# Moving the window pooling of one layer from VectorE sums to banded matrix products on TensorE

### What does this kernel compute?

```python
POOL_WINDOWS = (2, 4, 8, 16)

def pool_mix(h, w_pool, scale):
    B, T, D = h.shape
    hg = h.reshape(B, T, 4, 256)
    cs = concatenate([zeros, cumsum(hg, axis=1)], axis=1)
    t = jnp.arange(T)
    for g, w in enumerate(POOL_WINDOWS):
        lo = jnp.clip(t - w // 2, 0, T)
        hi = jnp.clip(t - w // 2 + w, 0, T)
        s = cs[:, hi, g] - cs[:, lo, g]
        outs.append(s / (hi - lo) - hg[:, :, g])
    pooled = jnp.stack(outs, axis=2)
    y = jnp.einsum('btgc,gcd->btgd', pooled, w_pool).reshape(B, T, D)
    return y * scale

# in each layer i, for the context and for the latents
x = x + g1 * mix(modulate(rms_norm(x), sh1, sc1))
x = x + g2 * conv_ffn(modulate(rms_norm(x), sh2, sc2))
```

### What was edited?

The order of the two linear steps is turned round. TensorE first multiplies the normalised tokens by the group matrices, with the tokens as the left operand: ten strips of 128 tokens by 512 features, in the buffers (`freq`) and in the order of the Fourier layer's first stage. ScalarE and VectorE take each strip as high and low part. Then, for each of the eight chunks of 128 output features, 13 matmuls multiply these token-major strips by banded matrices, which hold the window averages less the identity with the edges included, and leave the result feature-major again. The bands come by one DMA, are rounded by one ScalarE instruction, and GpSimd makes a low part for the context columns and the eight edge columns only. The first half of the layer's norm is made in the tail of the preceding FFN, as for the other mixers, and VectorE makes the scaling of the second half in place of GpSimd. All four group matrices are rounded in that tail. A run of 28 filler matmuls (`keep_busy`) stands before the strips, and the filler before this layer's FFN has 48 in place of 56.

```diff
-IDLE_BEFORE_STATISTICS, IDLE_BEFORE_FFN = 34, {0: 48, 1: 56, 3: 36}
+IDLE_BEFORE_STATISTICS, IDLE_BEFORE_FFN, IDLE_BEFORE_POOL = 34, {0: 48, 1: 48, 3: 36}, 28
...
+        pool_raw = place("pool_raw", [P, GROUPS, POOL_COLS], f32, e_at)
+        pool_hi = place("pool_hi", [P, GROUPS, POOL_COLS], f32r, tables_at + 16 * UNIT)
+        pool_lo = place("pool_lo", [P, GROUPS, P + 2 * REACH], f32r, tables_at + 16 * UNIT + 4 * GROUPS * POOL_COLS)
...
+        def pool_weights(w, g):
+            return w[g // 2][:, 2 * GROUP * (g % 2):2 * GROUP * (g % 2 + 1)]
+        def pool_bank(m):
+            return (sacc[1], acc[0], acc[1])[m % 3]
...
-            def pooling():
...
-                n.chunk += KC
+            def pool_mix():
+                n.chunk += 2 * KC
+                for j in range(GROUPS):
+                    cut(j, n.split + j, pool_weights(w_hi, j), pool_weights(w_lo, j), 2 * GROUP)
+                pool.wait_ge(bands_rounded, 1)
+                for at_, size, to in ((CTX_BAND, P, 0), (FIRST_BAND, REACH, P), (FIRST_BAND - REACH, REACH, P + REACH)):
+                    done = nc.gpsimd.tensor_tensor(pool_lo[:, :, to:to + size], pool_raw[:, :, at_:at_ + size],
+                                                   pool_hi[:, :, at_:at_ + size].bitcast(f32), ALU.subtract)
+                done.then_inc(bands_split, 1)
+                n.split += 4
+                n.unit += 4
+                for j in range(2):
+                    ring(j, n.split + j, pieces=4)
...
             def pool_mix():
-                for j in range(KC):
-                    u = j // 2
-                    pe.wait_ge(unit_done[u], n.unit // SLOTS + 1)
-                    pe.wait_ge(result_taken, n.result - 1 + j)
-                    for k in range(2):
-                        c = 2 * u + k
-                        pe.wait_ge(h_ready, n.chunk + c + 1)
-                        done = product(acc_halves(j % 2), weights(u, 2 * (j % 2) + k),
-                                       token_halves(h_hi[:, c, :], h_lo[:, c, :]), k == 0, k == 1)
+                r0 = n.result
+                keep_busy(sacc[1][:, 1, :], IDLE_BEFORE_POOL)
+                for i, (pair, t) in enumerate(STAGE1_ORDER):
+                    first = 0 if t == 0 else LAT0 + P * (t - 1)
+                    pe.wait_ge(result_taken, r0 + i - 3 if i >= 4 else r0)
+                    for g in range(2):
+                        if t == 0:
+                            wait_unit(n.unit + 2 * pair + g)
+                        for k in range(2):
+                            c = 4 * pair + 2 * g + k
+                            pe.wait_ge(h_ready, n.chunk + (0 if t < 2 else KC) + c + 1)
+                            done = product([strip(i)[:, g * GROUP:(g + 1) * GROUP]],
+                                           [hh[:, c, first:first + P] for hh in (h_hi, h_lo)],
+                                           [[pool_weights(w, 2 * pair + g)[:, k * GROUP:(k + 1) * GROUP]]
+                                            for w in (w_hi, w_lo)], k == 0, k == 1)
                     done.then_inc(result_ready, 1)
-                n.chunk += KC
-                after_project(n, 4)
+                    if i == 1:
+                        second_statistics()
+                n.chunk += 2 * KC
+                pe.wait_ge(bands_split, 1)
+                for m in range(KC):
+                    g, bank = m // 2, pool_bank(m)
+                    if m < 3:
+                        pe.wait_ge(result_taken, r0 + (STAGE1 if m else STAGE1 - 3))
+                    else:
+                        pe.wait_ge(result_taken, r0 + STAGE1 + m - 2)
+                    z_hi, z_lo = ([f[:, t, m * P:(m + 1) * P] for t in range(5)] for f in freq)
+                    band = lambda at_, size: pool_hi[:, g, at_:at_ + size]
+                    edge = lambda at_, size: pool_lo[:, g, at_:at_ + size]
+                    def add(to, size, tokens, bands, first=False, last=False):
+                        return nc.tensor.matmul(bank[:, 1, to:to + size], tokens, bands, start=first, stop=last)
+                    nc.tensor.matmul(bank[:, 0, 0:CTX], z_hi[0], band(CTX_BAND, CTX), start=True, stop=False)
+                    nc.tensor.matmul(bank[:, 0, 0:CTX], z_hi[0], edge(0, CTX), start=False, stop=False)
+                    nc.tensor.matmul(bank[:, 0, 0:CTX], z_lo[0], band(CTX_BAND, CTX), start=False, stop=True)
+                    add(0, SPLIT, z_hi[1], band(FIRST_BAND, SPLIT), first=True)
+                    add(SPLIT, LAT - SPLIT, z_hi[3], band(FIRST_BAND + SPLIT, LAT - SPLIT))
+                    add(0, REACH, z_hi[1], edge(P, REACH))
+                    add(0, P + REACH, z_lo[1], band(FIRST_BAND, P + REACH))
+                    add(2 * P - REACH, BAND, z_lo[3], band(MID_BAND, BAND))
+                    add(P - REACH, BAND, z_hi[2], band(MID_BAND, BAND))
+                    add(P - REACH, BAND, z_lo[2], band(MID_BAND, BAND))
+                    add(LAT - P - REACH, P + REACH, z_hi[4], band(LAST_BAND, P + REACH))
+                    add(LAT - REACH, REACH, z_hi[4], edge(P + REACH, REACH))
+                    add(LAT - P - REACH, P + REACH, z_lo[4], band(LAST_BAND, P + REACH), last=True
+                        ).then_inc(result_ready, 1)
+                n.result = r0 + STAGE1 + KC
+                n.unit += 4
+                n.squared += KC
...
+            def before_pool(u):
+                def following(z):
+                    if 1 <= z <= GROUPS:
+                        g = z - 1
+                        round_unit((u + g) % SLOTS, (u + g) // SLOTS + 1, pool_weights(w_hi, g), 2 * GROUP)
...
-                        if nxt in ("fnet", "mla"):
+                        if nxt is not None:
                             modulated(layer + 1)
-                        project_last(count, (layer + 1, SH1, SC1) if nxt in ("fnet", "mla") else None,
+                        project_last(count, (layer + 1, SH1, SC1) if nxt is not None else None,
                                      {"fnet": before_fnet(u), "mla": before_mixer(u, UNIT),
-                                      "pool": before_mixer(u, 2 * GROUP), None: lambda z: None}[nxt])
+                                      "pool": before_pool(u), None: lambda z: None}[nxt])
...
-                def pooled_hi(c):
...
-                    done.then_inc(h_rounded, 1)
+                r0 = n.result
+                def take_stage1(i):
+                    pair, t = STAGE1_ORDER[i]
+                    take(r0 + i, [(stage1_of(0, t, pair)[0], strip(i))])
+                take_stage1(0)
+                take_stage1(1)
                 root_half(1)
-                pool_norm(layer, pooled_hi)
-                round_pooled(KC - 1)
-                for j in range(KC):
-                    if j % 2 == 1:
-                        u = j // 2 + 2
-                        round_ring(u % SLOTS, n.unit // SLOTS + u // SLOTS + 1, n.result + j + 1,
-                                   2 * GROUP if u < 4 else UNIT)
-                    act.wait_ge(result_taken, n.result + j + 1)
-                    square(x[:, j, :])
-                after_project(n, 4)
+                for c in range(KC):
+                    norm_chunk(layer, SH1, SC1, 1, c)
+                    if c in (0, 2):
+                        take_stage1(2 + c // 2)
+                act.wait_ge(bands_loaded, 16)
+                nc.scalar.activation(pool_hi[:], pool_raw[:], ACT.Copy).then_inc(bands_rounded, 1)
+                for i in range(EARLY_STAGE1, STAGE1):
+                    take_stage1(i)
+                n.result += STAGE1
+                n.unit += 4
+                for m in range(KC):
+                    act.wait_ge(result_taken, n.result + m + 1)
+                    square(x[:, m, :])
+                    if m < 2:
+                        round_ring(m, n.unit // SLOTS + 1, n.result)
+                n.result += KC
+                n.squared += KC
                 second_pair(n.unit, layer)
...
+                    if kind == "pool":
+                        act.dma_start(pool_raw[:], a["bands"]).then_inc(bands_loaded, 16)
...
-                steps = [0]
...
-                step(last)
+                r0 = n.result
                 for z in range(2):
-                    last = nc.vector.tensor_tensor(gate_pool[:, :, z], mod[:, layer % 2, G1:G1 + KC, z],
-                                                   pool_scale, ALU.mult)
-                step(last)
+                    nc.vector.tensor_tensor(gate_pool[:, :, z], mod[:, layer % 2, G1:G1 + KC, z], pool_scale, ALU.mult
+                                            ).then_inc(gate_scaled, 1)
+                def take_stage1(i):
+                    pair, t = STAGE1_ORDER[i]
+                    n.rounded += 1
+                    take(r0 + i, n.rounded, [(stage1_of(1, t, pair)[0], stage1_of(0, t, pair)[0], strip(i))])
+                take_stage1(0)
+                take_stage1(1)
                 recip_half(1)
-                clear_sum()
```

(147 more changed lines are left out.)

### Where does the old version spend its time?

One profiled execution on the slowest core, in us unless ns is written; L12 is line 12 of the kernel. 1 busy time (PEld: TensorE's weight loads), 2 busy tenths in 40 slices (PEclk: granted clock), 3 DMA queues, 4 the chain that ended last, 5 costly groups with the idle time before them and its releaser, 6 DMA issues.

```text
span 2805.1 us, 45983 instructions
## 1 busy us (share of the span) xinstructions
PE 2616.2 (93%) x17507; PEld 2574.2 (92%) x17507; DVE 1606.0 (57%) x2742; ACT 918.2 (33%) x1369; POOL 831.6 (30%) x413
## 2 busy tenths in 40 slices
PE   6899999993899999998998999999999889999998
PEld 6799999993899999987888889999999889999997
DVE  5877567767773665654434346745656775323235
ACT  4133232232432332333332234323323434323232
POOL 0023334444333333412111122333344112333332
PEclk9999999996999999999999999999999899999999
DMA  7534344440142443411111111433434221222222
GB/s 272 195 104 162 123 136 150 150 158 17 61 157 98 135 141 129 165 62 65 46 40 37 38 57 57 143 113 127 142 121 158 83 68 53 73 71 74 75 75 76
DMA packets 84189, 294.96 MB, mean 105 GB/s; under 512 B 9760, under 2 KB 13280, under 8 KB 83808
## 3 DMA queue, kind: packets, MB, share of 16 engines
q1 hardware_dynamic: 77760, 283.15, 29.8%
q10 hardware_dynamic: 6304, 10.05, 1.0%
HBM read 290.23 MB, written 2.93 MB: 105 GB/s over the span
## 4 chain that ended last, share of the span: by engine, by line
PE 69%; DVE 12%; issue 9%; ACT 4%; POOL 3%; DMA 2%; ACTq 0%; SPq 0%; DVEq 0%; POOLq 0%
PE acc L665 65%; PE sacc L665 3%; POOL w_lo L530 2%; DMA raw<-in_stream 2%; DVE x L1980 1%; DVE first_products L2178 1%; DVE products L2022 1%; DVE rows L1856 1%; DVE rows L1849 1%; DVE h_lo L1872 1%; PE sacc L900 1%; DVE pt_lo L1898 1%; DVE rows L2009 1%; ACT w_hi L1233 0%; DVE scratch L2366 0%
## 5 line engine op out<-in xcount | busy, mean ns | idle before, releaser
L530 POOL TENSOR_TENSOR w_lo<-raw,w_hi 128x1024 fp32r<-128x1024 f32 (+3 forms) x317 | 719.1, 2273 | 1775.9 <-ACT w_hi L1233 1775.9
L665 PE MATMUL acc<-h_hi,w_hi 128*128 128x322 f32 x2880 | 904.9, 314 | 67.4 <-DVE x L2000 27.4
L665 PE MATMUL acc<-h_lo,w_hi 128*128 128x322 f32 x2880 | 900.1, 313 | 0.0
L665 PE MATMUL acc<-h_hi,w_lo 128*128 128x322 f32 x2880 | 899.3, 312 | 0.0
L665 PEld LDWEIGHTS acc<-h_hi,w_hi 128*128 128x128 f32 x2880 | 547.5, 190 | 74.3 <-issue 46.3
L665 PEld LDWEIGHTS acc<-h_lo,w_hi 128*128 128x128 f32 x2880 | 550.5, 191 | 0.2
L1233 ACT ACTIVATE w_hi<-raw 128x1024 fp32r<-128x1024 f32 (+2 forms) x283 | 293.0, 1036 | 779.8 <-PE acc L665 747.7
L665 PEld LDWEIGHTS acc<-h_hi,w_lo 128*128 128x128 f32 x2880 | 546.9, 190 | 0.0
L2022 DVE SCALAR_TENSOR_TENSOR products<-raw,cond 128x1024 f32<-128x1024 f32 x304 | 429.2, 1449 | 2.9 <-issue 2.5
L2077 DVE SCALAR_TENSOR_TENSOR conv<-acc,conv_w,conv 128x644 f32<-128x644 f32 x168 | 149.4, 889 | 367.5 <-ACT conv L1470 264.1
L665 PE MATMUL acc<-g_hi,w_hi 128*128 128x322 f32 x1120 | 350.0, 313 | 5.8 <-POOL w_lo L530 5.8
(11 more groups left out here) (255 smaller groups left out, 3693.0 us busy)
## 6 DMA issues: line engine op xcount, KB each, us to landing
raw<-in_stream SPq DMA_DIRECT2D x540, 512.0 KB, 3.3
x<-in_x ACTq DMA_DIRECT2D x1, 2576.0 KB, 15.0
cond<-in_cond ACTq DMA_DIRECT2D x2, 1024.0 KB, 5.4
out_y<-y ACTq DMA_DIRECT2D x2, 644.0 KB, 4.4
out_y<-y ACTq DMA_DIRECT2D x8, 161.0 KB, 2.8
rows<-in_rope ACTq DMA_DIRECT2D x1, 644.0 KB, 3.9
nyquist_raw<-in_nyquist ACTq DMA_DIRECT2D x1, 512.0 KB, 7.4
conv_w<-in_conv_w ACTq DMA_DIRECT2D x4, 88.0 KB, 2.9
```

What stands on the lines that cost most here:

```text
L530: done = nc.gpsimd.tensor_tensor(lo[:, cols], raw[slot][:, cols], hi[:, cols].bitcast(f32), ALU.subtract)
L665: done = nc.tensor.matmul(o, lhs[lp], rhs[rp][half], start=first and z == 0, stop=last and z == 2)
```

### How long did it take before?

| | |
|---|---|
| time, median of 3 runs | 2812.45 us (2800.29 to 2813.83) |
| the profiled execution | 2806.85 us |
| its span | 2805.1 us, mean granted clock 0.972 |
| PE busy | 2616.2 us (93%) |
| DVE busy | 1606.0 us (57%) |
| ACT busy | 918.2 us (33%) |
| POOL busy | 831.6 us (30%) |
| chain that ended last, by engine | PE 69%, DVE 12%, issue 9%, ACT 4%, POOL 3%, DMA 2% |

### What did the forecast say?

VectorE was taken to bound the pooling layer; 31.2 + 2 + 22.7 + 9.5 = 65.4 us against 85.4 gave a 20 us gain, perhaps some 2 us more. Forecast 2791 us, range 2779 to 2802 us.

### What happened to the run time?

Run time went down by 1.1%.

The kernel takes 2777.35 us (median of 4 runs, 2776.25 to 2779.23) against 2809.84 us before (4 runs, 2800.29 to 2813.83): a ratio of 0.989, with a 95% interval of 0.9863 to 0.9917. Measured once more beside eleven runs of the kernel before it took 2779.53 us against 2805.25 us, a ratio of 0.9907 (0.9892 to 0.9921). So it is faster, by 25.7 to 32.5 us; I had forecast 2791 us and a gain of about 20 us.

What follows compares the result with a forecast made beforehand.

Steps and rivals of the forecast that it cites:

- Main cause: Pooling layer: VectorE's norm and window sums set the end, 50.3 us from first statistics to first update, with TensorE waiting.
- the first stage: Pooling, from the FFN's end to the last strip: 31.2 us as in the Fourier layer, plus 2 us for the first tile.
- The start and the updates: Pooling's update, square and sum chain: pace stays at 2.84 us each, eight about 22.7 us; layer 85.4 us from first statistics.
- The starting point: Whole kernel: the earlier median of 2812.45 us, from which a 20 us gain was forecast to give 2791 us.
- The end of the layer: Behind the updates: statistics, root, reciprocal and first norm chunks take 9 to 10 us, the weight load being there in time.
- The half norm: Norm begun before the pooling layer: its earlier start may give some 2 us more, and nothing is off the path.
- The fillers: Filler matmuls in front of the pooling strips: may cost 3 us, not in the sum.
- The feared case: Pooling's band matmuls in series with updates, adding 8 times 2.8 us, plus 3 us for bands: 2818 us; slower's chance 0.03.
- The clock as rival: TensorE in pooling: granted clock noted at 0.50, the 1.2 GHz level; the prediction gave this no separate gain or chance.

### Why the prediction fell short: right mechanism, mis-sized terms

**Main cause, as said.** I had said that VectorE's window sums set the end and that TensorE waited for them on both sides. The measured outcome, 2777.35 us against 2809.84 us, comes from the removal of that chain. From VectorE's first reciprocal in the tail of FFN 0 (the FFN ahead of the layer) to the first one behind the layer the traces have 97.1 us before and 68.2 us after; the spans differ by 28.6 us. With nothing but the shifted additions and edge factors taken out of the kernel before, that stretch fell to 76.8 us and the time to 2786.4 us, against 2806.15 us beside it. The rest of the new form takes away the next limit as well, which was GpSimd at 3.57 us a chunk.

**The step that failed: the first stage, sized after the Fourier layer.** I took 31.2 us from the end of the FFN to the last strip, since the Fourier layer shows that, and 2 us for the first band tile: 33.2 us to the first update of `x`. It was 27.7 us (655.82 to 683.51), 5.5 less. These rows of the Fourier layer, in the chain of waits of the kernel before, are the ones to compare with:

```profile
2214.83 4.61 PE acc L665 x24
...
2220.91 2.08 DVE rows L1849
```

Three parts are shorter here. The Fourier layer's first 24 matmuls take 4.61 us, partly at the lower clock, and its reciprocal starts 9.7 us after the FFN's end (2220.91 against 2211.25). In the pooling, behind the fillers, they take 3.00 us, and the reciprocal starts 7.6 us after (663.43 against 655.82). From that reciprocal to the end of VectorE's last take (the writing of a strip's low part) the Fourier layer, with its Nyquist pieces and fold sums, needs 21.5 us, the pooling 19.9 us. And the first band tile costs no 2 us: it needs features that earlier strips hold, so its last matmul ended with the last take, and the update began at 683.51, 0.2 us behind it.

**The start and the updates.** TensorE goes on 1.2 us sooner behind FFN 0, counted from the tail's reciprocal: the first statistics, which wait for the sum of squares, came 18.8 us after it before, and the fillers, which wait for nothing, come 17.6 us after it now (655.82). The updates I kept at 22.7 us; from the first update to the end of the eighth sum it was 21.4 us (683.51 to 704.91), as each has two pieces in place of three (0.93 against 1.06 us). The chain of update, square and sum was foreseen, its small gain was not. From the last sum to the next FFN's first product I had 9.5 us, and it was 9.4. Together these terms make 8.1 us, and counted to that product (737.90 before, 714.32 after) the gain is 28.1 us, my 20 and these 8.1. The layer stretch, which ends at the reciprocal, has 0.8 us more.

**The starting point.** The median that I started from, 2812.45 us of three executions, was high: thirteen and eleven later ones of the same kernel gave 2806.15 and 2805.25 us. So of the 13.7 us between 2791 and 2777.35 some 6 were in the start and the rest, about, in the terms above. The two medians of the new kernel lie on either side of my lower bound of 2779 us, 2777.35 below it and 2779.53 above.

**The end of the layer.** I said that the weight load would be there in time. It was: ScalarE went from the last square over both units to the root, 703.98 to 705.87, without a wait. With the FFN's first two weight units rounded at the sixth and eighth update instead of the first two, the same stretch was 74.6 us and the time 2790.2 us. So this small reordering is worth 6.4 us in the trace. The parts overlap: 20.3 us for the sums, 6.4 for this order and 4.7 for the half norm (below) make 31.4, more than 28.9.

**The half norm.** I said that nothing of the work was off the path. Put back into the layer, the first half of the norm takes 9.5 us of VectorE but lengthens the stretch by 4.7 us. The kernel took 2787.34 us so. That sentence was too strong: in the tail the same work puts off the FFN's last update by 2.6 us, and VectorE then waits 2.5 us behind it.

**The fillers.** I said that they might cost 3 us, and left these out of the sum. They cost nothing: without the 28 matmuls ahead of the strips TensorE waited 3.15 us at the same place, and the 24 matmuls behind took 4.62 us in place of 3.00, as the granted clock fell to its lower level. Without them the stretch was 0.9 us longer and the kernel took 2782.38 us, which the spread (2775.03 to 2784.64) doesn't tell from 2777 to 2780.

**The feared case.** The band matmuls in series with the updates did not come about. A tile's 13 matmuls took 1.5 us at the upper level of the clock, hidden under 2.68 us; at the lower level they took 2.9 us (692.75 to 695.64), which is slightly more than an update, but TensorE had run ahead by then: at 690.10 it was waiting 0.60 us for an update to free its bank. The price that I gave, 2.8 us a tile, is near that of the lower level by luck, as I took it from 322-column products and a tile's products have 8 to 320 columns; what failed to come was the series. I had also feared 3 us for the bands holding ScalarE. Their rounding took it 2.78 us, but TensorE had strips to work on throughout (9.88 us from 672.05 without a wait).

**The clock as rival.** Before the change TensorE had spent 24 us of the pooling almost without work, at a granted clock of 0.50, 1.2 GHz. With 310 filler matmuls that kept it at 1.00 there, the kernel before took 2809.92 us, ratio 1.0013: no gain. The Trainium skill, page "TensorE: Matmul & The Clock Gate", section "Terms", puts the penalty of such time at about that time multiplied by the share of the clock that is lost, here half of it. By that rule I estimate that the mean clock's rise from 0.972 to 0.982 should have saved 28 us (1.0% of 2805 us). The measurement disagrees and decides: TensorE had no work on the path in that time, so the lower level cost nothing. In the new layer TensorE's strips are on the path, and there it does cost: the matmuls started 0.21 us apart at 0.50 (672.4 to 676.7, behind four waits of 0.51 to 2.15 us) and 0.12 us apart at 1.00 (677.2 to 681.7). For the 20-odd slow ones that makes an estimate of 2 us, which no run here tried to win.

### What carries over to other kernels?

When one engine's chain of small dependent steps leaves TensorE empty, turn it into more TensorE work, and find the next limit by removing the chain in the old kernel: here that gave 20 of the 29 us. A stage borrowed from elsewhere in the kernel is a good ruler only after its extra pieces and its cold start are taken off. Look also at what an engine does just ahead of a step that everybody waits for: two roundings moved from the end to the start of a loop were worth 6.4 us of the layer.

### What did the runs show of the hardware that I had not expected?

**VectorE slows down beside GpSimd.** In the timeline of VectorE in the kernel before, the four 8-column edge factors of a chunk, and the subtraction behind them, take very different times:

```profile
666.45 2.08 DVE L2376 SCALAR_TENSOR_TENSOR window<-scratch,padded 128x648 f32<-128x648 f32 x1
...
670.66 2.54 DVE L2374 TENSOR_TENSOR scratch<-scratch,gains 128x8 f32<-128x8 f32 x4
673.24 0.84 DVE L2376 SCALAR_TENSOR_TENSOR window<-scratch,padded 128x648 f32<-128x648 f32 x1
...
701.47 0.40 DVE L2374 TENSOR_TENSOR scratch<-scratch,gains 128x8 f32<-128x8 f32 x4
```

and GpSimd's timeline of the same kernel tells when it was at work:

```profile
666.28 1.56 POOL L539 TENSOR_TENSOR rows<-x,rows 128x644 f32<-128x644 f32 x1
669.47 2.10 POOL L544 TENSOR_TENSOR h_lo<-window,h_hi 128x128 fp32r<-128x128 f32 x2 [1.63 <-ACT h_hi L1633]
671.53 1.57 POOL L539 TENSOR_TENSOR rows<-x,rows 128x644 f32<-128x644 f32 x1
...
697.77 2.10 POOL L544 TENSOR_TENSOR h_lo<-window,h_hi 128x128 fp32r<-128x128 f32 x2 [3.81 <-ACT h_hi L1633]
```

The four factors took 2.54 us under GpSimd's work and 0.40 us with GpSimd idle (701.47); the same subtraction of 648 columns took 2.08 us beside the GpSimd instruction of 666.28 and 0.84 us at 673.24, with GpSimd idle. So part of the old chain's length was made by the very engine that helped it. An estimate from that timeline: the factors of the eight chunks took 12.4 us, where eight times 0.40 would be 3.2, and one subtraction took 1.2 us more than the others, so GpSimd's work cost VectorE some 10 us. The Trainium skill, "GPSIMD Engine Reference", section "Key points", says that GpSimd shares its SBUF interfaces with VectorE and contends with instructions that have two SBUF inputs, as these have; the trace agrees. How much of the 20.3 us this contention alone makes was not tried.

**The same code takes 512 or 515 us.** Between a reciprocal in the tail of FFN 1 and one in the tail of the attention's projection the kernel before took 515.5 us (1200.8 to 1716.3), the kernel after 512.1 us (1177.7 to 1689.8), with the same code. Windows at the same place of it, before:

```profile
1610.00:1670.00 60.00, 56.02 (x386) 52.12 (x385) 26.91 (x71) 21.09 (x54) 6.70 (x3) 0.94 0.10 36
```

and after:

```profile
1587.00:1647.00 60.00, 54.92 (x398) 50.81 (x398) 27.72 (x75) 21.81 (x58) 6.69 (x3) 1.00 0.10 33
```

The granted clock is 0.94 there in one and 1.00 in the other. It isn't the change: the kernel before with the 310 fillers also took 512.1 us (1201.3 to 1713.4) at a clock of 1.00, and the kernel after without its fillers 515.6 us (1178.7 to 1694.3) at 0.94. The executions of the kernel before go the same way as a whole: those with a mean granted clock of 0.976 or 0.977 took 2800.1 to 2805.0 us, those with 0.971 took 2809.5 to 2815.2. So such steps of 3 us, not the layer, can be much of why the medians differ by more or less than the layer stretch does.
